# One layer of a conditioned encoder on 8 cores: constant matrices built on chip, small tables packed, row tables spread by matmul

## The edit

It takes most of what the tables from the host held and makes it on the chip.

- facts, 128 x 192 words, holds c, the three keep columns, the frequencies, iota, bada, gains, vnorm, lbt and pos. It is ACT's first transfer, and the sigmoid of c waits for it.
- lrow is one row of 256 words. TensorE spreads it over 128 partitions by a matmul with a row of ones into bank 0, and ScalarE copies it to lqk.
- The identity, both folding matrices, the triangles and the four masks are made by GpSimd in twelve steps, each of which waits for the one before; the last four wait for facts. TensorE waits for all twelve before the first slab.
- quarter, 4 x 2 x 512 words, takes the place of b2q and fgq in SP's order. GpSimd makes sel (4 x 128) after `ob_ready`; after the second half's scores TensorE spreads both rows of quarter with it into banks 0 and 6, and ScalarE copies them out between the exponent of `route(1)` and the first Gelu.
- VectorE makes g2q before the 17th dot, not before the fifth.

```diff
@@ sync @@
-                    for t, n in ((keys, "keys"), (b2q, "b2q"), (fgq, "fgq")):
+                    for t, n in ((keys, "keys"), (quarter, "quarter")):
@@ gpsimd @@
+            def where(out, in_, pattern, base, per_partition, op):
+                made_step(pool.affine_select(out, in_, pattern, op, 0.0, base=base, channel_multiplier=per_partition))
...
+            where(ident, ones[:, :], [[-1, P]], 0, 1, ALU.is_equal)
+            for d, sign in ((MAJ, 1), (MIN, -1)):
+                where(tri[d], ones[0:OWN, 0:OWN], [[-sign, OWN]], 0, sign, ALU.is_ge)
+            made_step(pool.tensor_tensor(fold, ident[:, 0:OWN], ident[:, OWN:2 * OWN], ALU.add))
+            for n in range(2, NG):
+                made_step(pool.tensor_tensor(fold, fold, ident[:, OWN * n:OWN * n + OWN], ALU.add))
+            made_step(pool.tensor_copy(consts[:, C_SUM4:C_SUM4 + P]..., fold...broadcast_to([P, NG, OWN])))
+            where(later, ones[:, :], [[1, P]], 0, -1, ALU.is_gt)
+            pool.wait_ge(S("ld_small"), 16)
+            made_step(pool.tensor_scalar(consts[:, C_M00:C_M00 + P], later, keep(0), None, ALU.mult))
+            made_step(pool.tensor_scalar(consts[:, C_M01:C_M01 + P], ones[:, :], keep(0), None, ALU.mult))
+            made_step(pool.tensor_scalar(consts[:, C_M11:C_M11 + P], later, keep(1), None, ALU.mult))
+            made_step(pool.tensor_scalar(later, later, keep(2), None, ALU.mult))
...
+            pool.wait_ge(S("ob_ready"), 1)
+            where(sel[:, :], ones[0:NG, :], [[1, P]], 0, -OWN, ALU.is_ge)
+            where(sel[:, :], sel[:, :], [[-1, P]], OWN - 1, OWN, ALU.is_ge)
@@ scalar @@
-            act.dma_start(cs[:, :], a["cT"]).then_inc(S("ld_c"), 16)
-            for t, n in small:
-                act.dma_start(t[:], a[n]).then_inc(S("ld_small"), 16)
+            act.dma_start(facts[:, :], a["facts"]).then_inc(S("ld_small"), 16)
+            act.dma_start(lrow[:, :], a["lrow"]).then_inc(S("ld_row"), 16)
...
+            act.wait_ge(S("l_spread"), 1)
+            act.activation(lqk[...], ps[0][:, 0:4 * DK], ACT.Copy).then_inc(S("l_kept"), 1)
...
+            act.wait_ge(S("quarters_spread"), 1)
+            for t, bank in ((b2q, 0), (fgq, 6)):
+                act.activation(t[:, :], ps[bank][:, :], ACT.Copy).then_inc(S("quarters_kept"), 1)
@@ tensor @@
-            pe.wait_ge(S("ld_small"), 16 * len(small))
+            pe.wait_ge(S("ld_row"), 16)
+            pe.matmul(ps[0][:, 0:4 * DK], ones[0:1, :], lrow[:, :], start=True, stop=True).then_inc(S("l_spread"), 1)
...
             column_sums(1)
+            pe.wait_ge(S("consts_made"), CONSTS_MADE)
+            pe.wait_ge(S("l_kept"), 1)
...
+            pe.wait_ge(S("x1q_ready"), 1)
+            pe.wait_ge(S("consts_made"), CONSTS_MADE + 2)
+            for n, bank in ((0, 0), (1, 6)):
+                mm = pe.matmul(ps[bank][:, :], sel[:, :], quarter[:, n, :], start=True, stop=True)
+            mm.then_inc(S("quarters_spread"), 1)
@@ vector @@
                 if pair_n == GROUP:
                     route(1)
                     gates(1)
-                    dve.wait_ge(S("gate2_done"), 1)
-                    dve.wait_ge(S("ld_peer"), 48)
-                    step("gate2_ready", dve.tensor_tensor(g2q[:, :], ps[1][:, :], b2q[:, :], ALU.add))
                 n = gather_at["u", pair_n]
                 gathered(dve, n)
+                if pair_n == PAIRS // 2:
+                    dve.wait_ge(S("gate2_done"), 1)
+                    dve.wait_ge(S("quarters_kept"), 2)
+                    step("gate2_ready", dve.tensor_tensor(g2q[:, :], ps[1][:, :], b2q[:, :], ALU.add))
```

More of the change, by code:

```diff
@@ L55 @@
 GROUP = 4
+CONSTS_MADE = 12
 SBUF_BASE, SBUF_END = 16512, 229344
@@ L152, in layer @@
         b2q = place("b2q", [P, W])
+        quarter = place("quarter", [NG, 2, W])
+        sel = place("sel", [NG, P])
         fgq = place("fgq", [P, W])
@@ L202, in layer @@
         ada = place("ada", [P, 5, KT])
-        bada = place("bada", [P, 5, KT])
-        gains = place("gains", [P, 2, KT])
+        facts = place("facts", [P, F_W])
         a1 = place("a1", [P, KT])
@@ L227, in layer @@
         tri = [consts[0:OWN, C_TRI + d * OWN:C_TRI + (d + 1) * OWN] for d in range(2)]
-        iota = consts[:, C_IOTA:C_IOTA + TOPK]
+        iota = facts[:, F_IOTA:F_IOTA + TOPK]
+        bada = facts[:, F_BADA:F_GAINS].rearrange("p (s k) -> p s k", k=KT)
+        gains = facts[:, F_GAINS:F_VNORM].rearrange("p (s k) -> p s k", k=KT)
+        vnorm = facts[:, F_VNORM:F_LBT]
+        lbt = facts[:, F_LBT:F_POS].rearrange("p (d r h) -> p d r h", r=2, h=HEADS)
+        pos = facts[:, F_POS:F_W].bitcast(I32)
         ps = [ctx.enter_context(nc.psum_tensor(f"ps{i}", [P, W], F32)) for i in range(8)]
@@ L326, in freed @@
             eng.wait_ge(S("u_dotted" if table == "u" else "v_used"), pair + 1)
-        small = [(consts, "consts"), (bada, "b_ada"), (gains, "gains"), (vnorm, "vnorm"), (lbt, "lbt"), (lqk, "lqk"),
-                 (pos, "pos")]
         block = ctx.enter_context(nc.Block())
@@ L386, in _ @@
             act.wait_ge(S("ones_set"), 2)
+            act.wait_ge(S("l_spread"), 1)
+            act.activation(lqk[:, :, :].rearrange("p a n -> p (a n)"), ps[0][:, 0:4 * DK], ACT.Copy).then_inc(S("l_kept"), 1)
             act.wait_ge(S("x_summed"), 4)
@@ L945, in _ @@
             dve.wait_ge(S("c_sig"), 1)
-            step("cs_ready", dve.tensor_tensor(cs[:, :], cs[:, :], ce[:, :], ALU.mult))
+            step("cs_ready", dve.tensor_tensor(cs[:, :], facts[:, F_C:F_C + KT], ce[:, :], ALU.mult))
             ada_chunks(KT)
@@ L1267, in _, with facts_of @@
             dve.scalar_tensor_tensor(sqf[:, :], x1q[:, :], sm[:, 28:29], fgq[:, :], ALU.mult, ALU.mult).then_inc(S("out_ready"), 1)
[L1270 to L1292, removed]
+def facts_of(c, minor, b_ada, gains, vnorm, lbt, pos):
+    base, t = OWN + minor, np.arange(T)
+    keep = np.stack([(t >= base)[:P], (t >= base)[P:], ((t >= OWN) & (t < base))[:P]], 1)
+    inv = np.power(np.float32(500000.0), -np.arange(0, ROPE, 2, dtype=np.float32) / np.float32(ROPE))
+    rows = lambda v: np.broadcast_to(v, (P, v.shape[0]))
+    places = np.ascontiguousarray(np.stack([pos[:P], pos[P:], np.tile(pos[:OWN], NG)], 1).astype(np.int32)).view(np.float32)
+    parts = [c, keep, rows(inv), rows(np.arange(TOPK)), b_ada.reshape(P, -1), gains.reshape(P, -1), vnorm, lbt.reshape(P, -1)]
+    return np.concatenate([v.astype(np.float32) for v in parts] + [places], 1)
 def kernel(**inputs):
@@ L1321 @@
         "w_ada": whole(x["w_ada"][0].reshape(KT, P, 6, 4, W)[:, :, by_use].transpose(2, 0, 1, 3, 4)),
-        "cT": cols(x["c"][0]),
-        "b_ada": np.stack([cols(b_ada[s]) for s in range(5)], 1),
-        "gains": np.stack([cols(x["norm1_g"][0]), cols(x["norm2_g"][0])], 1),
-        "vnorm": np.stack([x["diff_subln_g"][0], x["hgrn_norm_g"][0]], 1),
-        "lqk": wide(np.stack([x["diff_lq1"][0], x["diff_lk1"][0], x["diff_lq2"][0], x["diff_lk2"][0]])),
+        "lrow": np.concatenate([x["diff_lq1"][0], x["diff_lk1"][0], x["diff_lq2"][0], x["diff_lk2"][0]]).reshape(1, 4 * DK),
         "keys": np.stack([x["peer_keys1"][0], x["peer_keys2"][0]]).transpose(3, 0, 1, 2),
-        "b2q": quarters(b_ada[5]),
-        "fgq": quarters(x["final_norm_g"]),
+        "quarter": np.stack([b_ada[5].reshape(NG, W), x["final_norm_g"].reshape(NG, W)], 1),
         "u": x["peer_u"][0],
@@ L1343 @@
         own = {
-            "consts": constants(minor),
+            "facts": facts_of(cols(x["c"][0]), minor, np.stack([cols(b_ada[s]) for s in range(5)], 1),
+                              np.stack([cols(x["norm1_g"][0]), cols(x["norm2_g"][0])], 1),
+                              np.stack([x["diff_subln_g"][0], x["hgrn_norm_g"][0]], 1),
+                              np.stack([lbt["hgrn_lb_fwd" if flipped else "hgrn_lb_bwd"],
+                                        lbt["hgrn_lb_bwd" if flipped else "hgrn_lb_fwd"]], 1), pos),
             "xT": xT,
-            "pos": np.stack([pos[:P], pos[P:], np.tile(pos[:OWN], NG)], 1),
             "w_maj": f_fwd if flipped else f_bwd,
             "w_min": f_bwd if flipped else f_fwd,
-            "lbt": np.stack([lbt["hgrn_lb_fwd" if flipped else "hgrn_lb_bwd"],
-                             lbt["hgrn_lb_bwd" if flipped else "hgrn_lb_fwd"]], 1),
         }
```

42 lines of the change are left out of this document (27 added, 15 removed).

## The program it belongs to

```python
ada = silu(c) @ w_ada + b_ada            # 6 vectors: shift1, scale1, gate1, shift2, scale2, gate2
h   = rmsnorm(x, norm1_g) * (1 + scale1) + shift1
q, k, v, hq, ff, fb, i, g, ga, gb = split(h @ w_in)
A   = diff_attention(rope(q), rope(k), v, lam)   # 8 heads; lam from 4 vectors of 64 numbers
B   = hgrn2(hq, ff, fb, i, g, lower_bounds)      # gated scan forward plus backward
y   = sigmoid(ga) * (A @ w_bra) + sigmoid(gb) * (B @ w_brb)
x   = x + gate1 * (y @ w_out)
h2  = rmsnorm(x, norm2_g) * (1 + scale2) + shift2
s   = scores of (h2 @ w_query) against two key tables; 8 heads, the best 16 experts of 16384 each
x   = x + gate2 * sum(gelu(h2 . u[e]) * p[e] * v[e] for e in chosen)
return rmsnorm(x, final_norm_g)
```

## Where the time went without the edit

| | us |
|---|---|
| median of 3 runs | 972.57 |
| lowest, highest | 971.63, 973.46 |
| the profiled execution | 972.17 |
| its span, slowest core (core 6) | 970.4 |
| spans of all 8 cores | 965.2 to 970.4 |
| busy: PE 611.2, DVE 368.3, ACT 99.0, POOL 76.4 | |
| moved by the DMA engines | 323.79 MB |

### Profiler output for the unedited kernel

One profiled execution on the slowest core, in us unless ns is written; L12 is line 12 of the kernel. 1 busy time (PEld: TensorE's weight loads), 2 busy tenths in 40 slices (PEclk: granted clock), 3 DMA queues, 4 the chain that ended last, 5 costly groups with the idle time before them and its releaser, 6 DMA issues.

```text
span 970.4 us, 6139 instructions; the slowest of 8 cores (965.2 to 970.4 us)
## 1 busy us (share of the span) xinstructions
PE 611.2 (63%) x2476; PEld 251.9 (26%) x2476; DVE 368.3 (38%) x396; ACT 99.0 (10%) x175; POOL 76.4 (8%) x71
## 2 busy tenths in 40 slices
PE   0140197778987898778977978986657623323325
PEld 0140142223532343234333335432113300000000
DVE  3569854344444334334333111000021483333341
ACT  0110020001101000100101232110011100000000
POOL 0000000000000000000100000000000663333300
PEclk9965579899889989998988988586566655555555
DMA  8999999999999999999999999999999899999995
GB/s 276 340 340 341 343 338 344 343 345 341 337 347 341 340 341 342 339 339 348 344 335 339 345 340 334 337 343 341 333 336 345 281 343 343 347 323 342 346 337 186
DMA packets 45677, 323.79 MB, mean 334 GB/s; under 512 B 5840, under 2 KB 5968, under 8 KB 6480
## 3 DMA queue, kind: packets, MB, share of 16 engines
q1 hardware_dynamic: 35136, 253.51, 76.5%
q0 software_dynamic: 9216, 67.11, 20.3%
q10 hardware_dynamic: 1296, 2.77, 0.9%
HBM read 323.11 MB, written 0.26 MB: 333 GB/s over the span
## 4 chain that ended last, share of the span: by engine, by line
DMA 68%; PE 20%; DVE 8%; POOL 1%; issue 1%; SPq 1%; ACT 0%; POOLq 0%; DVEq 0%
PE ps L604 10%; DMA ring<-u_dram,eidx 9%; DMA ring<-w_i_dram 9%; DMA ring<-w_ada_dram 9%; DMA ring<-v_dram,eidx 8%; DMA ring<-w_out_dram 6%; DMA ring<-w_v_dram 6%; DMA ring<-w_maj_dram 5%; DMA ring<-w_gb_dram 5%; DMA ring<-w_k_dram 5%; DVE acc L926 4%; PE ps L618 3%; DMA ring<-w_query_dram 3%; DMA ring<-w_min_dram 3%; PE ps L642 1%; PE ps L634 1%
## 5 line engine op out<-in xcount | busy, mean ns | idle before, releaser
L604 PE MATMUL ps<-ring,hT 128*128 128x512 f32 x576 | 293.6, 667 | 70.9 <-DMA ring<-w_i_dram 17.8
L926 DVE SCALAR_TENSOR_TENSOR acc<-ring,cs,acc 128x2048 f32<-128x2048 f32 x90 | 211.6, 2351 | 224.3 <-DMA ring<-w_ada_dram 221.6
L604 PEld LDWEIGHTS ps<-ring,hT 128*128 128x128 f32 x576 | 119.4, 213 | 234.0 <-issue 148.4
L896 PE MATMUL ps<-ring,fa 128*32 128x512 f32 x224 | 53.2, 1044 | 109.8 <-DMA ring<-v_dram,eidx 92.6
L618 PE MATMUL ps<-ring,hT 128*32 128x512 f32 x448 | 62.9, 647 | 9.4 <-DMA ring<-w_gb_dram 9.4
L1252 DVE CUSTOM_DVE_ANT_0 ring<-ring,h2rep 128x2048 f32<-128x2048 f32 x21 | 48.0, 2291 | 54.5 <-DMA ring<-u_dram,eidx 54.3
L642 PE MATMUL ps<-ones,acc 128*128 128x1 f32 x160 | 25.8, 295 | 56.2 <-DVE acc L926 56.2
L896 PEld LDWEIGHTS ps<-ring,fa 128*32 128x32 f32 x224 | 5.8, 139 | 157.2 <-issue 98.5
L634 PEld LDWEIGHTS ps<-consts,ps_sb 128*128 128x128 f32 x224 | 36.1, 245 | 27.2 <-issue 27.1
L642 PEld LDWEIGHTS ps<-ones,acc 128*128 128x128 f32 x160 | 25.4, 253 | 59.2 <-DVE acc L926 56.7
L354 POOL TENSOR_SCALAR oml<-lb 128x2048 f32<-128x2048 f32 x1 | 4.0, 4017 | 465.8 <-ACT lb L482 465.8
(11 more groups left out here) (232 smaller groups left out, 326.5 us busy)
## 6 DMA issues: line engine op xcount, KB each, us to landing
ring<-w_ada_dram SPq DMA_DIRECT2D x96, 1024.0 KB, 26.5
ring<-w_ga_dram SPq DMA_DIRECT2D x16, 1024.0 KB, 24.2
ring<-w_gb_dram SPq DMA_DIRECT2D x16, 1024.0 KB, 26.2
ring<-w_out_dram SPq DMA_DIRECT2D x16, 1024.0 KB, 29.3
ring<-w_query_dram SPq DMA_DIRECT2D x16, 1024.0 KB, 29.6
ring<-w_k_dram SPq DMA_DIRECT2D x8, 1024.0 KB, 25.3
ring<-w_q_dram SPq DMA_DIRECT2D x8, 1024.0 KB, 21.8
ring<-w_v_dram SPq DMA_DIRECT2D x8, 1024.0 KB, 27.6
```

The costliest lines, as they stand in the source:

```text
L604: mm = pe.matmul(ps[t][:, :], hT[:, 4 * j + k, P * t:P * t + P], ring[:, c % RING, k, :], start=(j == 0 and k == 0), stop=(j == 3 and k == 3))
L896: mm = pe.matmul(ps[2][OWN * g:OWN * g + OWN, :], fa[:, (pair // GROUP) % 2, pair % GROUP, :], slots[slot_of[n % N_SLOTS]][:, W * g:W * g ...
L926: ins = dve.scalar_tensor_tensor(d, w, cs[:, k:k + 1], d, ALU.mult, ALU.add)
```

## Timing with the edit

About level: a run takes 0.49% less time than it did.

| | before, us | the change, us |
|---|---|---|
| median (5 runs each) | 972.57 | 967.70 |
| lowest, highest | 971.05, 973.46 | 966.74, 969.35 |
| ratio, 95% interval | | 0.9951, 0.9939 to 0.9962 |
| the profiled execution, its span | 972.17, 970.4 | 967.70, 965.8 |

The change is 4.9 us faster (3.7 to 5.9). The forecast was 3.8 us, to 968.7, with a range of 966.7 to 971.2.

A forecast was written before the change was run, and what follows sets the result against it. The kernel was taken as bound by a stream of bytes at 341.5 GB/s. Bytes removed (-3.16 us) and small rows (-0.67) summed to -3.83 us, other terms 0, giving 968.7 us; range 966.7 to 971.2.

The forecast's parts named there:

- The rule: Whole stream: a byte not moved saves its time at 341.5 GB/s; net 1,080,320 bytes fewer give -3.16 us.
- The early bytes: Start: 572,416 bytes fewer, 1.68 us; a rival held them hidden, leaving -1.49 us, 971.1 us, chance 0.13.
- The small rows: Queue q10, first 70 us: 0.78 us excess put down to small-row transfers, a seventh kept, -0.67 us.
- The start fills sooner: 2 to 8 us: three issues instead of nine fill queues sooner; taken as 0, rival -1.2 us, 967.5 us, chance 0.10.
- The first reader, ScalarE, TensorE and g2q: Later sigmoid of c, lambda row, quarters' matmuls and copies, moved gate sum: each covered by waits, taken as 0.
- GpSimd's masks: Twelve steps at some 0.5 us, 6 us in all, bound 4.02 us each; done before TensorE needs them, cost 0.
- The slower rival: Start: GpSimd's steps and VectorE's chunk sums shut each other out; +14.2 us, 986.7 us, chance 0.06.

The follow-up runs named there:

- a dose: The change with three unused loads of 1,048,576 bytes, late on SP's queue or early on ACT's: 8.8 and 9.3 us slower than the change.
- the late part: The kernel before with only quarter and sel in place of b2q and fgq: 1.5 us faster than before, ratio 0.9984.
- Bytes back: The change with 572,416 unused bytes loaded ahead of x on ACT's queue: 2.3 us, measured again 2.8 us, faster than the kernel before.
- The early part alone: The change with b2q and fgq loaded in full again and g2q ahead of the fifth dot: 2.4 us faster than the kernel before.
- the split kernel: The change with facts loaded in seven transfers by column ranges instead of one: 2.7 us faster than the kernel before, ratio 0.9971.
- a row of twelve: The change with a memset and twelve GpSimd multiplies on unused data ahead of the last four masks: 13.1 us slower than the kernel before.

## Review

### Why the prediction was right, and where not

- **The rule** (a byte is worth its time at the stream's rate, wherever it is taken out or put in) held: 8.8 and 9.3 us for a dose priced at 9.2, and 1.5 us for the late part priced at 1.49.
- **The early bytes** were not hidden, so that rival is out: 9.9 us at the first column sum were still 9.9 at the first gather. The 1.68 us are confirmed only as 1.3 with an error of 0.4.
- **The small rows**, -0.67 us, is the step that failed. It read the excess of q10's time as theirs. Without small rows the excess stays (0.50 and 0.38 us by the cores' means), and with them it is 0.17. That the sum came out near all the same is luck as far as this term goes: another gain of about its size stood in for it. "Bytes back", which has the packing, the masks and the moved g2q but no early saving, is 2.0 us under before in mean span, of which the late part takes 1.2 (1.49 by bytes), so 0.5 to 0.8 us (error 0.3) are left. The early part alone, with g2q at its old place, leaves as much: 2.35 less the 1.68 of its bytes, 0.7.
- **The start fills sooner**, put at 0 in the sum and at 1.2 us as a rival: from 2 to 8 us the share rose from 0.80 to 0.90, but the rate only from 232 to 239 GB/s, which is 0.1 us of stream. The 1.2 us are not there. But up to 70 us the new start keeps the engines busier (0.968 against 0.946, and 0.959 on another chip) and moves 0.9 to 1.1 us of stream more. The 0.5 to 0.8 us fit in there, so the term taken as 0 was most likely not 0, and half or more of it came after 24 us, not where the rival looked. These are single executions of each kernel. Whether fewer issues, the tables gone from the queue, or x's earlier landing make it, stays open; with x issued later the share stayed at 0.971.
- **The first reader, ScalarE, TensorE and g2q** at 0: their rows show the cover that was named. The copies took 0.57 and 0.58 us, and the quarters' matmuls 3.78 us for four passes, between the bounds of 2.4 and 4.7.
- **GpSimd's masks** at 0: the twelve steps took 5.5 us in all where 6 were assumed (1.48 of them a blocked step). The upper end of 4.02 us was itself a blocked instruction. It was read as a duration. VectorE's row beside it, and the same multiply on core 2 of the same execution, 1.89 us, would have told.
- **The slower rival** had the right mechanism. Its first half, durations on GpSimd less the idle time of VectorE, was wrong: what counts is that each chunk sum beside a multiply grew by 3.2 us. Its second half came near: the queue was to cover 9.6 us of the delay, which leaves 14.6 of 24.2, and 16.5 were lost. In the change itself the masks are short, eight of them are made before VectorE starts, and nothing of it was left.

### What to carry to other kernels

Where one stream of transfers is busy from end to end, count the bytes and divide by its rate; the arithmetic that takes their place is free as long as the queue holds. Building a table on GpSimd is safe when its instructions are short or run before VectorE's do, and the check is the durations of both engines where they overlap. Ask of every odd duration in a trace what ran beside it, and what the same instruction took on the other cores, before it is used as a price. And when a part of a queue's time is put down to one cause, average it over the cores first: here the scatter between cores was as large as the term.

### What the runs showed of the hardware

- A GpSimd multiply of 128 x 2048 took 1.90 us alone and 4.02 us when a chunk sum had begun before it; when it had begun first, the chunk sum took 3.79 us instead of 2.35; in a row of twelve each took 5.55 us (median) and the chunk sums 5.53 instead of 2.35 us.
- A first column sum 24.2 us late cost 16 us, one 5 us late at most 1.5. The ring of ten chunks took up some 8 us of the first delay and most of the second.
- x (2 MB) landed 17.3 us after its issue at 1.81 us and 15.1 to 15.8 us after one at 7.3 to 9.9 us, but 36.5 us after one at 6.57 us behind eight smaller transfers on the same queue, and 32.2 to 33.7 us behind eight in the split kernel. Eight transfers ahead of it on its queue, not its place in time, is what the slow ones share; how the engines come to that was not tested.
